# Attention's query projection in seven half-depth products per pair of chunks, with LN1's rows and their differences taken from banks

**Profiler page.** The page is one execution under the profiler, slowest core; times in us unless marked ns, Lnnn a source line. Parts: engine busy times, 40 slices in busy tenths (PEclk is TensorE's granted clock), DMA queues, the critical chain, the costliest instruction groups (busy, mean ns, idle before and its releaser), DMA issues.

```text
span 1125.1 us, 22856 instructions
## 1 busy us (share of the span) xinstructions
PE 1097.2 (98%) x9498; PEld 1048.3 (93%) x9498; DVE 664.1 (59%) x1182; ACT 491.5 (44%) x947; POOL 490.2 (44%) x306
## 2 busy tenths in 40 slices
PE   7999999999999999999999999999999999999995
PEld 7998878898899999999999679999999999999995
DVE  6889658773576624785301425768846856861137
ACT  6465315222234522236723424775456346435414
POOL 5433141001132433446643054565864874694503
PEclk9999999999999999999999999999999999999998
DMA  8224414001127322333464753222331251143102
GB/s 250 82 95 141 119 72 124 22 22 38 38 76 86 92 81 90 113 108 120 148 238 164 273 189 112 76 75 76 104 122 39 76 169 57 44 152 105 38 1 85
DMA packets 46868, 115.71 MB, mean 103 GB/s; under 512 B 15536, under 2 KB 18096, under 8 KB 46384
## 3 DMA queue, kind: packets, MB, share of 16 engines
q1 hardware_dynamic: 40880, 109.10, 30.6%
q10 hardware_dynamic: 5888, 5.18, 2.3%
HBM read 103.26 MB, written 7.53 MB: 98 GB/s over the span
## 4 chain that ended last, share of the span: by engine, by line
PE 82%; DVE 6%; ACT 5%; issue 2%; DMA 1%; POOL 1%; SPq 1%; ACTq 0%; DVEq 0%; POOLq 0%
PE bank L798 40%; PE bank L1431 14%; PE bank L1416 9%; PE bank L1385 5%; PE bank L1109 3%; PE bank L819 1%; PE bank L881 1%; PE bank L1299 1%; PE bank L1287 1%; SPq L631 1%; PE bank L1269 1%; ACT w_hi L1480 1%; DMA w_raw<-w 1%; ACT bank L1759 1%; PE bank L1052 1%
## 5 line engine op out<-in xcount | busy, mean ns | idle before, releaser
L732 POOL TENSOR_TENSOR w_lo<-w_raw,w_hi 128x1024 fp32r<-128x1024 f32 x68 | 168.6, 2481 | 346.0 <-ACT w_hi L1480 346.0
L798 PE MATMUL bank<-x_hi,w_hi 128*128 128x288 f32 x608 | 184.3, 303 | 0.0
L798 PE MATMUL bank<-x_lo,w_hi 128*128 128x288 f32 x608 | 179.4, 295 | 0.0
L798 PE MATMUL bank<-x_hi,w_lo 128*128 128x288 f32 x608 | 178.8, 294 | 0.0
L773 POOL TENSOR_TENSOR ff_blocks_more<-ff_raw,ff_blocks_more 128x512 fp32r<-128x512 f32 x91 | 128.5, 1435 | 77.8 <-ACT ff_blocks_more L1924 77.8
L1480 ACT ACTIVATE w_hi<-w_raw 128x1024 fp32r<-128x1024 f32 x84 | 89.1, 1061 | 93.2 <-PE bank L798 63.2
L798 PEld LDWEIGHTS bank<-x_hi,w_hi 128*128 128x128 f32 x608 | 114.0, 187 | 5.8 <-issue 4.3
L798 PEld LDWEIGHTS bank<-x_hi,w_lo 128*128 128x128 f32 x608 | 114.4, 188 | 0.0
L798 PEld LDWEIGHTS bank<-x_lo,w_hi 128*128 128x128 f32 x608 | 114.2, 188 | 0.0
L773 POOL TENSOR_TENSOR ff_blocks<-ff_raw,ff_blocks 128x512 fp32r<-128x512 f32 x55 | 77.6, 1433 | 38.1 <-ACT ff_blocks L1924 38.1
L1924 ACT ACTIVATE ff_blocks_more<-ff_raw 128x512 fp32r<-128x512 f32 x91 | 53.5, 621 | 56.7 <-DMA ff_raw<-w 17.7
(11 more groups left out here) (480 smaller groups left out, 3343.5 us busy)
## 6 DMA issues: line engine op xcount, KB each, us to landing
w_raw<-w SPq DMA_DIRECT2D x92, 512.0 KB, 3.6
ff_raw<-w SPq DMA_DIRECT2D x56, 512.0 KB, 3.9
kv<-kT SPq DMA_DIRECT2D x16, 512.0 KB, 6.9
kv<-v SPq DMA_DIRECT2D x16, 512.0 KB, 7.5
u<-u SPq DMA_DIRECT2D x32, 105.5 KB, 2.2
xraw<-xT SPq DMA_DIRECT2D x4, 576.0 KB, 6.9
sst<-sdelta SPq DMA_DIRECT2D x4, 512.0 KB, 5.8
sdelta_out<-sst ACTq DMA_DIRECT2D x4, 512.0 KB, 3.1
```

Of the source, the lines that this page charges most:

```text
L732: nc.gpsimd.tensor_tensor(wlo[:, s], raw[:, s % RAW], whi[:, s].bitcast(f32), sub)\
L798: ins = nc.tensor.matmul(bank[:, 0:b - a], lhsT=w[:, kb], rhs=cols_of(m, kb, a, b), start=(opens and i == 0 and j == 0), stop=(closes and ...
```

**Starting point.**

- time, median of 3: 1127.51 us (1126.26 to 1127.57)
- profiled execution, its own time: 1126.96 us
- its span: 1125.1 us
- granted TensorE clock: 0.995
- TensorE busy: 1097.2 us (98%)
- TensorE weight loads: 1048.3 us (93%)
- VectorE busy: 664.1 us (59%)
- ScalarE busy: 491.5 us (44%)
- GpSimd busy: 490.2 us (44%)
- chain that ended last: TensorE 82%, VectorE 6%, ScalarE 5%

**Computes.**

```python
mixed = jax.nn.sigmoid(g_a) * br_a + jax.nn.sigmoid(g_b) * br_b
h = layer_norm(DEEPNORM_ALPHA * x + mixed @ p['w_o'], p['ln1_g'], p['ln1_b'])
xq = (h @ p['w_xq']).reshape(B, L, X_HEADS, X_HEAD_DIM)          # 1024x1024 weights
sc = jnp.einsum('blhd,bmhd->bhlm', xq, mem_k) * (X_HEAD_DIM ** -0.5)
pr = jax.nn.softmax(sc, axis=-1)
xo = jnp.einsum('bhlm,bmhd->blhd', pr, mem_v).reshape(B, L, D_MODEL) @ p['w_xo'] 
h = layer_norm(DEEPNORM_ALPHA * h + xo, p['ln2_g'], p['ln2_b'])
ff = jnp.square(jax.nn.relu(h @ p['w_ff1'])) @ p['w_ff2']
```

**Change tried.** The 8 query chunks are taken as 4 pairs (m and m + 4), depth and tokens in halves. Each pair is seven products of 12 matmuls (4 depth blocks, 3 matmuls each, one span of 288 tokens), in the order 1, 5, 2, 6, 3, 7, 4. Products 5, 6, 3 and 7 take sums of weight blocks, made in place by VectorE; products 5, 6, 7 and 4 take the row differences t1 to t4, made in LN1 by VectorE, with a high part by ScalarE and a low part by VectorE each. A 128x512 block of weights is split at a time, in a ring of nine. Product 1 leaves its bank by ScalarE, the others by VectorE with a scale and an addition. The splits of the first four output chunks move into the attention, and the weight loads are put in another order.

```diff
+Q_BLOCKS, Q_RING, Q_AHEAD = 7 * PAIRS, 9, 7
+Q_MORE = Q_BLOCKS - KB
+
+
+def q_block(m, k):
+    return 7 * m + TURN.index(k)
+
+
+def q_reached(b):
+    return min(b + Q_AHEAD, Q_BLOCKS - 1)
...
+    def q_from(m, k):
+
+        e, h = {1: (0, 0), 2: (0, 1), 4: (1, 1), 5: (1, 0), 6: (0, 0), 3: (1, 0), 7: (0, 0)}[k]
+        return q_half(m, e, h), (q_loaded(m, e) if k in (1, 2, 4) else (S("sums"), sum_count(m - PAIRS, k)))
+
+    def q_w(b):
+
+        if b % Q_RING == 0:
+            return q_first[:, 0], q_first[:, 1]
+        chunk, h = divmod(b % Q_RING - 1, 2)
+        return whi[:, chunk, 4 * h:4 * h + 4], wlo[:, chunk, 4 * h:4 * h + 4]
...
+        def q_pair(m):
+            for e in range(2):
+                if m == 0:
+                    sp.wait_ge(lo_ready, chunk_count(TURNS3[-1]))
+                elif m == 1:
+                    sp.wait_ge(lo_ready, chunk_count(C_XQ - RAW + e))
+                else:
+                    sp.wait_ge(*q_lo(m - 2, 4 if e else 7))
+                dst, sem = (raw[:, e], raw_loaded[e]) if m % 2 else (q_raw[:, e], raw_loaded[RAW])
+                sp.dma_start(dst, A["w"][C_XQ + m + PAIRS * e]).then_inc(sem, 16)
+
+        def late_weights(first, last):
+            for c in range(first, last):
+                sp.wait_ge(lo_ready, chunk_count(c) - RAW)
+                sp.dma_start(raw[:, c % RAW], A["w"][stored_at(c)]).then_inc(raw_loaded[c % RAW], 16)
+
+        q_pair(0)
+        q_pair(1)
...
-        lo_parts(C_XQ, C_XO + RING)
+        for b in range(Q_BLOCKS):
+            pool.wait_ge(hi_ready, C_XQ + b + 1)
+            nc.gpsimd.tensor_tensor(q_w(b)[1], q_from(b // 7, TURN[b % 7])[0], q_w(b)[0].bitcast(f32), sub).then_inc(lo_ready, 1)
...
-        for g in range(0, 2):
-            for s in range(RING):
-                pe.wait_ge(lo_ready, g * RING + C_XQ + s + 1)
-                pe.wait_ge(taken[s % 2], g * 2 + (O_XQ + s) // 2)
-                if s == 0:
-                    gemm(s, out_pair(s)[:1], h1, [(kb, ln_step("ln1", "out", KB, WHOLE[0], kb + 1)) for kb in range(KB)], SPANS[:1])
-                    gemm(s, out_pair(s)[1:], h1, every, SPANS[1:]).then_inc(gemm_done, 1)
-                else:
-                    gemm(s, out_pair(s), h1, every).then_inc(gemm_done, 1)
-
-
-        pe.wait_ge(taken[0], O_XO // 2)
+        def q_product(m, k):
+
+            b = q_block(m, k)
+            if b >= 8:
+                pe.wait_ge(*q_freed(b - 8))
+            elif b in (0, 2):
+                pe.wait_ge(taken[b // 2], (O_MEM + 2 * KB) // 2)
+            pe.wait_ge(*q_lo(m, k))
+            hi, lo = q_w(b)
+            for i in range(PAIRS):
+                if m == 0:
+                    pe.wait_ge(*(lo_at({5: "t1", 6: "t2", 7: "t3", 4: "t4"}[k], "q", i) if k > 3
+                                 else ln_step("ln1", "out", KB, WHOLE[0], i + 1 + (0 if k == 1 else 4))))
+                x_hi, x_lo = q_part({1: "11", 2: "21", 3: "22", 4: "t4", 5: "t1", 6: "t2", 7: "t3"}[k], i)
+                for j, (w, x_) in enumerate(((hi, x_hi), (hi, x_lo), (lo, x_hi))):
+                    ins = nc.tensor.matmul(ps[b % 8][:, 0:HALF], lhsT=w[:, i], rhs=x_, start=(i == j == 0),
+                                           stop=(i == PAIRS - 1 and j == 2))
+            ins.then_inc(gemm_done, 1)
+
+        def q_freed(b):
+            m, k = b // 7, TURN[b % 7]
+            if k == 1:
+                return hi_at("p1", "q", m)
+            return taken_at({2: "c11", 6: "u", 5: "v", 3: "c12", 7: "u7", 4: "c21"}[k], "q", m)
+
+        for m in range(PAIRS):
+            for k in TURN:
+                q_product(m, k)
+
+        pe.wait_ge(*taken_at("c12", "q", PAIRS - 1))
...
-            A_(h1[0][:, j], r, ACT.Identity, bias=pc("b1", j), scale=pc("g1", j))
+            A_(h1[0][:, j], r, ACT.Identity, bias=pc("b1", j), scale=pc("g1", j)).then_inc(S("ln_aff"), 1)
             if j:
-                act.wait_ge(*ln_step("ln1", "out", KB, WHOLE[0], j))
+                act.wait_ge(*(new_at("t1", "q", j - 1) if j <= PAIRS else new_at("t4", "q", j - PAIRS - 1)))
             for h, half in enumerate(HALVES):
                 ins = A_(ps[1 + 2 * h][:, 0:HALF], res[:, j, half], ACT.Identity, bias=pc("b1", j), scale=pc("g1", j))
-            ins.then_inc(S("ln_aff"), 2)
+            if j < PAIRS:
+                aff, both = ln_step("ln1", "aff", KB, WHOLE[0], j + 1)
+                act.wait_ge(aff, both - 1)
+                ins = A_(res[:, j, half], res[:, j, half], ACT.Identity, bias=pc("b1", j), scale=pc("g1", j))
+            ins.then_inc(S("ln_aff"), 1)
...
+        def q_row_hi(t, i):
+            act.wait_ge(*new_at(t, "q", i))
+            A_(q_part(t, i)[0], q_row(Q_ROW[t], i), ACT.Copy).then_inc(S("hid_hi"), 1)
+
+        def q_block_hi(b):
+
+            m, k = b // 7, TURN[b % 7]
+            src, ready = q_from(m, k)
+            act.wait_ge(*ready)
+            if b >= Q_RING:
+                act.wait_ge(gemm_done, C_XQ + b - Q_RING + 1)
+            elif b:
+                act.wait_ge(gemm_done, C_XQ - (2 if b <= RING else 0))
+            A_(q_w(b)[0], src, ACT.Copy).then_inc(hi_ready, 1)
+
         for i in range(0, KB, 2):
             c = C_MEM + KB + i
             for mb in range(2):
                 act.wait_ge(gemm_done, c + mb + 1)
-                if mb:
+                A_(mv[:, mb, i * P:(i + 2) * P], out_pair(mb)[0][:, 0:2 * P], ACT.Copy).then_inc(taken[mb], 1)
+                if mb and i < 4:
                     split(c + RING)
-                A_(mv[:, mb, i * P:(i + 2) * P], out_pair(mb)[0][:, 0:2 * P], ACT.Copy).then_inc(taken[mb], 1)
+                    split(c + RING + 1)
+                for j in {0: (4,), 2: (5,), 3: (6,), 4: (7,)}.get(i + mb, ()):
+                    first_affine(j)
                 if mb == 0:
-                    for j in ((4,), (5, 6), (7,), ())[i // 2]:
-                        first_affine(j)
-            split(c + RING + 1)
+                    if i == 4:
+                        for t in range(PAIRS):
+                            q_row_hi("t1", t)
+                        for t in range(PAIRS - 1):
+                            q_row_hi("t2", t)
+                        q_block_hi(0)
+                    if i == 6:
+                        q_block_hi(3)
+                        q_block_hi(4)
+            if i == 4:
+                q_row_hi("t2", PAIRS - 1)
+                q_block_hi(1)
+                q_block_hi(2)
         act.wait_ge(taken[0], (O_MEM + 2 * KB) // 2)
         act.wait_ge(taken[1], (O_MEM + 2 * KB) // 2)
+        act.wait_ge(gemm_done, C_XQ)
+        for i in range(PAIRS):
+            q_row_hi("t3", i)
+        q_block_hi(5)
+        for i in range(PAIRS):
+            q_row_hi("t4", i)
+        q_block_hi(6)
         store(A["mk"][:], mk[:])
         store(A["mv"][:], mv[:])
-
-
-        act.wait_ge(*ln_step("ln1", "out", KB, WHOLE[0], KB))
-        with act.Fori(0, 2) as g:
-            for s in range(RING):
-                j = act.snap(g * RING + s)
-                act.wait_ge(gemm_done, g * RING + C_XQ + s + 1)
-                for h, half in enumerate(HALVES):
-                    ins = A_(aq[:, bass.ds(j, 1), half], out_pair(s)[h][:, 0:HALF].unsqueeze(1), ACT.Copy,
-                             scale=X_DIM ** -0.5)
-                ins.then_inc(taken[s % 2], 1)
-                split(C_XQ + RING + s, 2 * g)
-
+        for m in range(PAIRS):
+            for k in TURN:
+                b = q_block(m, k)
+                if k == 1:
+                    act.wait_ge(*q_done(m, 1))
+                    if m > 1:
+                        act.wait_ge(*taken_at("u", "q", m - 2))
+                    A_(row_of_step(m, "11"), ps[b % 8][:, 0:HALF], ACT.Copy, scale=X_DIM ** -0.5).then_inc(S("hid_hi"), 1)
+                for made in range(q_reached(b - 1) + 1, q_reached(b) + 1):
+                    q_block_hi(made)
...
+        def first_splits(n):
+            for s in (n, n + 1):
+                act.wait_ge(gemm_done, C_XQ + Q_BLOCKS - 7 + 2 * s)
+                split(C_XO + s)
...
+            first, second = ps[1][:, 0:HALF], ps[3][:, 0:HALF]
+            for bank, half in ((first, HALVES[0]), (second, HALVES[1])):
+                V.tensor_tensor(h1[1][:, j, half], bank, h1[0][:, j, half].bitcast(f32), sub).then_inc(S("ln_out"), 1)
+            i = j % PAIRS
+            r11, r12, r21, r22 = (q_row(which, i) for which in ("11", "12", "21", "22"))
+            if j < PAIRS:
+                V.tensor_tensor(r11, r12, first, sub).then_inc(S("hid_new"), 1)
+            else:
+                V.tensor_tensor(r12, second, r12, sub).then_inc(S("hid_new"), 1)
+                V.tensor_tensor(r22, second, r11, sub).then_inc(S("hid_new"), 1)
+                dve.wait_ge(*new_at("t2", "q", i))
+                V.tensor_tensor(r21, first, r22, sub).then_inc(S("hid_new"), 1)
...
+        def q_sum(m, k):
+
+            a11, a12, a21, a22 = q_half(m, 0, 0), q_half(m, 0, 1), q_half(m, 1, 0), q_half(m, 1, 1)
```

(143 more changed lines are left out.)

**Effect.** Run time stayed within half a per cent, up by 0.27%.

The changed kernel takes 1129.85 us (median of 17 runs, 1128.99 to 1133.27) against 1127.23 us before (17 runs). The ratio is 1.0027, 95% interval 1.0018 to 1.0036: slower by 2.6 us by the medians. Single times of either kernel fall into two groups some 3 us apart (the upper one has 4 of the 17 before and 5 of the 17 after), so medians are compared. The result is outside the predicted range, 0.35 us above its upper end.

The account below looks back on a forecast made before the run. The prediction took TensorE to bound the kernel (1097.2 of 1125.1 us busy). Its terms, -6.4 + 4 + 0.5 = about -2 us, gave 1125.3 us, with a range of 1121.3 to 1129.5 us.

Parts of the forecast that it names:

- TensorE bounds, and 48 matmuls are worth 6.4 us: Query projection: 336 matmuls replace 384, and the 48 that go away save 6.4 us of the bounding engine.
- The steady state fits: Query products: per pair of 11.2 us VectorE has about 8.5 us of work; should fit, with little to spare.
- LN1's end at about 556 us, and a row of about 15 us behind it, to about 571 us: Before the first pair: VectorE ends LN1, then makes four weight sums (1.5 us each) and sixteen low parts (0.5 us each).
- 4 us of waits in the first pair and 0.5 us of handovers later: Query projection: the losses added to the forecast, 4 us in the first pair and 0.5 us later.
- The last eviction sits behind a block that waits for the third sum: ScalarE's queue at the projection's start: the last memory eviction is held behind that block; no size of its own.
- The attention has room for the four moved splits: Attention behind the query projection: it takes the four moved splits; no time was added for them.
- The strongest way to the other side, a stall of 2 us in each of the four pairs, 1133 us: Query projection: slow VectorE operations stall each pair 2 us, start 6.5 us; about 1133 us; chance of over 0.2% slower 0.21.
- the forecast had -1.9: End of the query projection: the sum -6.4 + 4 + 0.5, which the prediction gave as about -2 us.

**Why the prediction was wrong.**

The change takes 48 matmuls (6.4 us) out of the query projection, and the kernel became 2.6 us slower (1129.85 against 1127.23 us). The main cause is VectorE's added work around the first pair of chunks: between LN1's last row at 558.3 us and 577.1 us it makes four sums of weight blocks and sixteen low parts of row differences, while TensorE wants the seven products of that pair from 562.4 us on. The projection lost 6.0 us, 5.7 of them in its first pair. With nothing but those low parts cut to 8 of 288 columns, the kernel took 1125.4 us, 4.4 us less than the changed one, and the projection 46.5 us instead of 50.5; the sums were not taken out by themselves. The second cause is ScalarE, busy for 13.00 of 13.00 us in 532 to 545 us already before the change, and the first product came 4.1 us later: with the four operations that the change adds there (a scale and a shift of LN1's rows) left out as well, the kernel took 1123.3 us.

Point by point:

- **TensorE bounds, and 48 matmuls are worth 6.4 us.** Right. A product takes 1.6 us where nothing waits. Of the 6.4 us, 4.4 us came back in the projection (46.5 against 50.9 us) once VectorE's low parts were short.
- **The steady state fits.** Right for this kernel, with less room than forecast. VectorE has seven evictions of 0.45 us in a pair, not the six that were counted, since product 7's bank is read twice. Behind the first pair no wait of TensorE shows in the projection, and its last three pairs lost 0.3 us together. But it had a late first pair in front of it: with two evictions of the memory's values moved forward in ScalarE's queue, and with the gap ahead of the third product filled by spare matmuls, the first pair was done 1.7 to 2.0 us sooner and the second took 12.6 to 12.7 us instead of 11.1.
- **LN1's end at about 556 us, and a row of about 15 us behind it, to about 571 us.** The chain was named rightly and priced too low. LN1 ended at 558.3 us, and the row took 18.9 us, to 577.1 us. The sixteen low parts were priced at 0.5 us each, from a stage in which such an operation took 519 ns on average; here they kept VectorE busy for 13.0 us. The four sums were priced too high, at 1.5 us each where they took 3.8 us in all, and 2.5 us in which VectorE waited for ScalarE's high parts of the same rows were not counted. The trace of the kernel before has a nearer row than the one that gave 519 ns. It is the same kind of low part at the start of the feed-forward layer (xcount, busy us, mean ns), with nearly the mean measured here:

```profile
L2771 DVE TENSOR_TENSOR hid_lo<-fresh,hid_hi 128x288 fp32r<-128x288 f32 x12 | 9.8, 818 | 6.7 <-ACT hid_hi L1933 6.7
```

```profile
L2750 DVE TENSOR_TENSOR q_rows<-res,q_rows 128x288 fp32r<-128x288 f32 x16 | 13.0, 871 | 2.5 <-ACT q_rows L1886 2.5
```

- **4 us of waits in the first pair and 0.5 us of handovers later.** Measured 5.7 us, waits and slowed products together, and 0.3 us. The first of these is the first term that failed.
- **Nothing was counted ahead of the first product.** This is the larger miss, 4.1 us. The prediction added up what VectorE has to do before the first product and did not add up ScalarE, which makes both the high parts of the memory's weights and the evictions of its values. TensorE waited there for a low part of the memory's weights (2.1 us), twice for evictions of the memory's values (2.1 us) and twice for evictions of its keys (0.8 us), where it had waited 1.4 us in all before. With the four added operations of 0.62 us left out, the waits for the keys were gone and the others 0.4 us shorter, and the first product came 2.0 us sooner. What the other 2 us hang on is not shown.
- **The last eviction sits behind a block that waits for the third sum.** It did: TensorE waited 2.7 us for it, and then ran at 1.2 GHz instead of 2.4 for some 6 us. But it was a symptom: with this eviction moved ahead of the block the kernel took 1130.0 us, with an earlier one moved forward as well 1128.7 us, and with the gap filled by 22 spare matmuls, so that the clock stayed high, 1130.1 us.
- **The attention has room for the four moved splits.** Right: the delay was 3.6 us at its start and 3.5 us at the output projection behind it.
- **The strongest way to the other side, a stall of 2 us in each of the four pairs, 1133 us.** Wrong in its place: all stalls were in the first pair and ahead of it. The kernel was slower, by another road.

The sum as it should have been: -6.4 + 4.1 ahead of the first product + 6.0 in the projection = +3.7 us at the end of the projection, where the forecast had -1.9. Of the 3.7 us, 2.3 us were left in the span. TensorE's wait for a low part in the output projection behind the attention gave back 0.7 us (0.3 against 1.0 us); where the rest was made up stays open.

The Trainium skill (SBUF — State Buffer, section "Who interferes with whom") states that a VectorE instruction with two SBUF inputs contends with a GpSimd instruction that reads SBUF, that the ports they share are an exclusive lock, and that the order of issue decides which of the two is blocked. The trace agrees. The sum of 128x512 that started at 562.46 us, with a GpSimd low part running until 563.69 us, took 1.78 us and ended at 564.2 us, while the three others of that row began with GpSimd idle and took 0.68 us each. Of the sixteen low parts, the nine that began while no GpSimd operation ran took 0.45 us each, and the seven that began beside one took 0.84 to 1.58 us. It is also why cutting a low part from 288 to 8 columns didn't make all of them short: the four behind the second sum still took 2.59 us.

**What to carry to other kernels.**

Here a scheme that trades matmuls for additions lost most at its start, ahead of its first product and in its first pair, with no products yet to hide the work behind. So add up every engine's work around the last input and the first products, the engine that was already full there above all, and compare it with the time in which the tensor engine wants it. An operation with two SBUF operands had two prices here, 0.45 us where no GpSimd operation was running when it began and up to 1.58 us where one was, so a mean hides what a short row can cost. GpSimd's busy share alone doesn't give the price: it was 0.64 from the first to the last such low part of the feed-forward layer, where 36 of the 48 averaged 519 ns and the other 12 averaged 818 ns, and 0.63 in the row here, where sixteen averaged 871 ns. A row of them is priced at both ends, and from the start of a stage rather than from its steady state. And when the trace names a queue's order as what a wait ended on, ask what the instruction ahead of it was waiting for: here moving it gained nothing that the times show, and shortening the row of work it waited for gained 4.4 us.

**What the runs showed of the hardware.**

In two executions a gap of the same length ended differently. In the changed kernel with ScalarE's last eviction of the memory's values moved ahead of two high parts, TensorE sat idle for 2.2 us up to 574.4 us and then ran at 1.2 GHz until about 578 us; with an earlier eviction moved forward as well it had a gap of 2.2 us up to 576.8 us and stayed at 2.4 GHz. TensorE's windows of the two, in this order:

```profile
572.00:574.00 2.00, 0.26 (x2) 1.00 0.37 156
574.00:576.00 2.00, 1.57 (x8) 0.71 1.04 422
576.00:578.00 2.00, 2.00 (x10) 0.50 1.04 360
```

```profile
574.00:576.00 2.00, 0.64 (x5) 1.00 0.16 66
576.00:578.00 2.00, 1.19 (x9) 1.00 1.04 426
```

And a stretch at the lower clock came in some executions with TensorE busy throughout. The profiled execution with both evictions moved forward, and that of the kernel before, at 140 to 160 us (in both, windows of 2 us show TensorE fully busy at 2.4 GHz from 138 to 152 us, and the first fell behind that):

```profile
140.00:160.00 20.00, 20.00 (x208) 0.83 0.01 2
```

```profile
140.00:160.00 20.00, 19.63 (x248) 1.00 0.03 11
```

The mean of 0.83 over 20 us is 6.8 us at half clock, 3.4 us lost, and the memory keys' first matmul came at 509.5 us there, against 506.1 us before. A difference of 0.3% between two single executions can be this alone, and what makes the clock fall there is open.
